# Gating and summing three mixer branches head by head inside the delta stage

## The chip, the cores and the metric

The kernel runs on one core of one Trainium2 chip. It is one program launched once, and its time is the device time of that launch in microseconds (us). The engines are called PE (the matrix engine), DVE (the vector engine), ACT (the scalar engine), POOL (GpSimd) and SP (the queue that issues the DMAs). PSUM is the memory that PE writes its products to; SBUF is the memory that all engines work in; the arrays with a name that ends in `_dram` lie in the chip's main memory.

## What is computed

The program computes two blocks on one sequence of 1024 tokens with 1024 channels, in float32. The first block (two attention layers with Fourier and pooling parts) is untouched here. The second block is a hybrid mixer with three branches, and an MLP behind it. Cut to what matters:

```python
proj = h @ w_in        # split into a_q, a_f, a_i, a_g, b_..., c_qkv, c_a, c_b, c_g, merge
o_a = gated_linear_attention(q_a, k_a, a_i, log_f_a)                 # 8 heads of 128
y_a = rmsnorm(o_a, hgrn_onorm) * silu(a_g)
o_b = gated_linear_attention(q_b, k_b, b_v, log_f_b)                 # 4 heads of 256
y_b = rmsnorm(o_b, gla_onorm) * silu(b_g)
qkv = silu(causal_short_conv(c_qkv, gdn_conv))
log_a_c = -exp(gdn_a_log) * softplus(c_a + gdn_dt_bias)
beta_c = sigmoid(c_b)
o_c = gated_delta_rule(l2norm(q_c) / sqrt(128), l2norm(k_c), v_c, log_a_c, beta_c)   # 8 heads of 128
y_c = rmsnorm(o_c, gdn_onorm) * silu(c_g)
g = sigmoid(merge)                                                    # three times 1024 columns
y = g[0] * y_a + g[1] * y_b + g[2] * y_c
x = x + rmsnorm(y @ w_out, ln_mix_post)
x = x + rmsnorm(squared_relu_mlp(rmsnorm(x, ln_mlp_pre), w_up, w_down), ln_mlp_post)
```

The kernel writes the sigmoid as (tanh(z/2) + 1)/2, with the half in the branch's gain.

## The kernel before

The second block is a row of stages with a barrier between them. In the profiled execution they lie as follows.

- `seven_products` (to 2838 us) makes all projections. A group of 1024 columns is 16 tiles of 128x512: PE multiplies (L980), ACT applies silu or tanh on the way out of PSUM, and SP stores the tile to `pt_dram` (channels by tokens) or `pn_dram` (tokens by channels). In the three groups of branch gates (a_g, b_g, c_g) POOL also multiplies each tile by the branch's norm gain before it is stored (L1165). The three merge groups are tanh alone, and POOL has no part in them.
- `gated_linear` (2842 to 3192 us) does branches a and b: 12 heads with 8 tiles of 128 tokens each, 96 tiles in one loop over `m`. ACT takes a small product out of PSUM in each tile (L2335), and PE's recurrence waits for it. The normed heads go to `o_dram[0]` and `o_dram[1]`.
- `gated_delta` (3198 to 3590 us) does branch c. First the gates of all heads are made from small arrays: a sum on DVE, sigmoid, exp, abs, exp and log on ACT, three small operations on DVE, and then two PE products with the triangular table (L3034). After it comes a loop over `h` from 0 to 8. Iteration h solves head h's chunk system (PE products of 64x64 blocks with a DVE mask and a DVE update in each of six levels, `masked` and `updated`), runs head h-1's recurrence, and prepares head h+1's queries and keys. POOL's part of an iteration, in this order: `first_turned(h)` (L2876, L2878), `decayed_queries(h)` (L2868), `causal_decay(h+1)` (L2863), `roots(h+1)` (L2851 to L2855, the inverse norms of the next head's queries and keys, which DVE's `normed(h+1)` at L2937 waits for), and `output_roots(h-1)` (L55 to L59, which ACT's `norm(h-1)` at L2781 waits for). An iteration's order is fixed on each engine by the code, and the engines meet only at semaphores. SP stores head h to `o_dram[2]` (the `oc_dram` of the profile) once `norm(h)` is done.
- `closing` (from 3594 us) merges, multiplies by `w_out`, norms, and goes on to the MLP. The merge works on 8 row tiles of 128 tokens. For each, SP loads nine blocks of 128x1024: three branches, their gates and their merge factors. DVE's `merge(t)` (L3718 to L3727) does eight operations of 128x1024 to give `y`; PE turns `y` (L3453) and multiplies it by `w_out` (L3458); then the norms follow. DVE's `merge(t+2)` stands between the norm operations of the tiles in progress. The four blocks of `w_up` for the MLP are loaded at t = 5.

All waits are counted semaphores, and nothing plans the order at run time. The functions that the change touches and what calls them, with the line numbers of the profile:

## Time and profile before

| what | us |
|---|---|
| median of 3 timed runs | 4416.27 (4415.55 to 4417.66) |
| the profiled execution's own time | 4427.55 |
| its span | 4425.8 |
| PE busy | 4057.0 (92%) |
| DVE busy | 2735.1 (62%) |
| ACT busy | 1845.4 (42%) |
| POOL busy | 777.1 (18%) |
| DMA | mean 124 GB/s, 547 MB |

The profiled execution took 11.3 us more than the median of the timed runs. Times of instructions are from the one profiled execution and count from the start of its span. PE is busy for 92% of it, but the share is a mean over stages: in the product stages PE is always busy, and the change touches the places between them. A row of an engine's timeline gives the start, the duration, the engine, the line, the operation with its names, and in brackets the time the engine had been idle before, with the one that released it.

### The profile page before, as it was taken

The page shows a single profiled execution, that of the slowest core. Times are in us where ns is not written, and L with a number is a line of the kernel's source. Part 1 is how long each engine was busy: PE and PEld are TensorE (multiplying, and loading weights), DVE is VectorE, ACT ScalarE, POOL GpSimd, SP SyncE. Part 2 cuts the span into 40 slices and gives each one's busy share as a digit, 9 for nine tenths or more (in the row PEclk, how much of TensorE's full clock was granted, in tenths as well). Part 3 has the DMA queues.
Part 4 walks back from the last instruction along what each step waited for, and adds up shares of the span by engine and source line. Part 5 has one row for each costly group of instructions (what it writes and reads, how often), then busy time and mean ns, then how long its engine had stood idle before and what let it go on. Part 6 is the DMA issues. An engine that isn't in the chain of part 4 may idle for free. (4 is left out here: it accounts for less than half of the span.)

```text
span 4425.8 us, 65769 instructions
## 1 busy us (share of the span) xinstructions
PE 4057.0 (92%) x25919; PEld 3160.6 (71%) x25919; DVE 2735.1 (62%) x3538; ACT 1845.4 (42%) x3370; POOL 777.1 (18%) x855
## 2 busy tenths in 40 slices
PE   8999889979997998999999999899779968999997
PEld 1788667758875776788788788666478844787786
DVE  1513677752167775556657777588656655656789
ACT  0412365542135553225633344466555523433533
POOL 0200400020040002000100220187423312222001
PEclk9999999989998998999999999899999989999998
DMA  7525421134232114134534444323231157224332
GB/s 261 175 105 168 140 70 46 51 126 151 103 129 99 51 44 146 67 128 146 196 116 171 160 157 176 117 92 107 97 118 64 40 205 266 81 105 157 110 124 81
DMA packets 274323, 547.01 MB, mean 124 GB/s; under 512 B 35961, under 2 KB 72153, under 8 KB 273773
## 3 DMA queue, kind: packets, MB, share of 16 engines
q1 hardware_dynamic: 274032, 543.05, 35.2%
q8 instruction: 193, 3.16, 0.3%
q14 instruction: 98, 0.79, 0.1%
HBM read 377.75 MB, written 165.23 MB: 123 GB/s over the span
## 5 line engine op out<-in xcount | busy, mean ns | idle before, releaser
L314 PE MATMUL p_ps<-p_wh,hi 128*128 128x512 f32 x896 | 352.7, 394 | 6.9 <-DVE p_wl L482 6.9
L1214 DVE TENSOR_TENSOR p_tl<-spare,p_th 128x1024 fp32r<-128x1024 f32 x156 | 196.9, 1263 | 250.9 <-ACT p_th L1032 250.9
L314 PE MATMUL p_ps<-p_wl,hi 128*128 128x512 f32 x896 | 350.7, 391 | 0.0
L314 PE MATMUL p_ps<-p_wh,lo 128*128 128x512 f32 x896 | 350.5, 391 | 0.0
L1032 ACT CAST p_th<-spare 128x1024 fp32r<-128x1024 f32 x156 | 163.6, 1049 | 420.6 <-PE p_ps L980 420.5
L980 PE MATMUL p_ps<-p_th,p_xh 128*128 128x512 f32 x784 | 306.5, 391 | 8.6 <-DVE p_tl L1214 8.6
L980 PE MATMUL p_ps<-p_th,p_xl 128*128 128x512 f32 x784 | 305.8, 390 | 0.0
L980 PE MATMUL p_ps<-p_tl,p_xh 128*128 128x512 f32 x784 | 305.7, 390 | 0.0
L980 PE MATMUL p_ps<-p_xh,p_th 128*128 128x512 f32 x672 | 265.3, 395 | 2.1 <-DVE p_tl L1214 2.1
L980 PE MATMUL p_ps<-p_xh,p_tl 128*128 128x512 f32 x672 | 264.0, 393 | 0.0
L980 PE MATMUL p_ps<-p_xl,p_th 128*128 128x512 f32 x672 | 263.7, 392 | 0.0
L482 DVE TENSOR_TENSOR p_wl<-p_raw,p_wh 128x2048 fp32r<-128x2048 f32 x40 | 91.5, 2292 | 245.0 <-ACT p_wh L406 245.0
L1165 POOL TENSOR_TENSOR p_stg<-p_stg,onorm 128x512 f32<-128x512 f32 x48 | 73.7, 1570 | 728.9 <-ACT p_stg L1043 728.9
L314 PEld LDWEIGHTS p_ps<-p_wh,hi 128*128 128x128 f32 x896 | 169.4, 189 | 42.9 <-DVE p_wl L482 6.5
L314 PEld LDWEIGHTS p_ps<-p_wh,lo 128*128 128x128 f32 x896 | 169.5, 189 | 35.7
L314 PEld LDWEIGHTS p_ps<-p_wl,hi 128*128 128x128 f32 x896 | 169.6, 189 | 34.7
L406 ACT CAST p_wh<-p_raw 128x2048 fp32r<-128x2048 f32 x40 | 76.1, 1908 | 259.3 <-PE p_ps L314 245.6
L1994 ACT COPY a_pT<-a_ps 128x512 f32<-128x512 f32 (+1 forms) x200 | 96.2, 511 | 198.2 <-PE a_ps L1929 196.4
L980 PEld LDWEIGHTS p_ps<-p_th,p_xh 128*128 128x128 f32 x784 | 147.6, 188 | 42.6 <-DVE p_tl L1214 11.8
L1941 PEld LDWEIGHTS a_ps<-v,a_pT 128*128 128x128 f32 x1312 | 164.3, 200 | 15.0 <-ACT a_pT L1994 10.3
L1941 PE MATMUL a_ps<-v,a_pT 128*128 128x128 f32 x1312 | 167.6, 284 | 6.5 <-ACT a_pT L1994 6.5
L980 PEld LDWEIGHTS p_ps<-p_th,p_xl 128*128 128x128 f32 x784 | 147.5, 188 | 30.7
(493 smaller groups left out, 10479.0 us busy)
## 6 DMA issues: line engine op xcount, KB each, us to landing
spare<-w_in SPq DMA_DIRECT2D x56, 1024.0 KB, 5.8
p_raw<-w_in SPq DMA_DIRECT2D x40, 1024.0 KB, 5.8
pn_dram<-p_stg SPq DMA_DIRECT2D x128, 256.0 KB, 2.1
p_dram<-p_stg SPq DMA_DIRECT2D x112, 256.0 KB, 2.0
pt_dram<-p_stg SPq DMA_DIRECT2D x104, 256.0 KB, 2.4
m_w<-w_mod SPq DMA_DIRECT2D x12, 2048.0 KB, 12.9
zm_ogm<-pn_dram SPq DMA_DIRECT2D x48, 512.0 KB, 10.2
p_rows<-pt_dram SPq DMA_DIRECT2D x36, 512.0 KB, 3.7
```

Source lines behind the costliest of these rows:

```text
L314: mm = pe.matmul(ps[:, u, :], lhsT, rhs, start=(kk == 0 and q == 0), stop=(kk == KD - 1 and q == 2))
L406: act.copy(wh[:, kh], raw[:, kh]).then_inc(s_wh[kh], 1)
L482: dve.tensor_tensor(wl[:, kh], raw[:, kh], wh[:, kh], ALU.subtract).then_inc(s_wl[kh], 1)
L980: mm = pe.matmul(ps[:, bank + j, :], lhsT, rhs, start=(kk == 0 and e == 0), stop=(kk == KH - 1 and e == 2))
L1032: act.copy(th[:, g % 2], (R11, T, R21, R12, R22, R11, R21)[i][:, 2 * u:2 * u + 2]).then_inc(s_hi, 1)
L1165: pool.tensor_tensor(x, x, gain.unsqueeze(1).to_broadcast([P, CH // n, n]), ALU.mult).then_inc(s_gn, 1)
L1214: dve.tensor_tensor(tl[:, g % 2], (R11, T, R21, R12, R22, R11, R21)[i][:, 2 * u:2 * u + 2], th[:, g % 2], ALU.subtract).then_inc(s_lo, 1)
L1941: mm = pe.matmul(tp(1)[:, 0:P], pT[:, k, :], C.v_sb[:, k0 + k, h * DV:(h + 1) * DV], start=(k == 0), stop=(k == nk - 1))
L1994: act.copy(pT[:, first:first + count, :].rearrange("p a b -> p (a b)"), tp(q % 2)[:, 0:count * P]).then_inc(s_tc, 1)
```

## The change

Four things are changed. First, POOL adds 1 to each of the 48 tiles of the merge groups in `seven_products`, and the tile's store waits for it. Second, the small arrays that delta's gates are made from, and the first two heads' rows, are loaded while `gated_linear` runs, and ACT and DVE make the gates between its tiles 85 and 89 of 96; the delta stage then begins with the two products of L3034. Third, the gating and summing are done per head in the delta stage. The 64 KB per partition that held `w_out` (called `spare`) hold eight blocks of 128x1024: four for gates and merge factors (`TG`), two for branch a's head, in which the sum grows (`OA`), and two for the gate of c (`GC`). SP loads eight column blocks of 512 KB per head, in pieces of 512 bytes. POOL multiplies and adds them in `factors` (six operations) and applies the result to the normed head in `gather` (two operations). The sum goes to `o_dram[2]`. Fourth, `merge(t)` and its 72 loads are gone from `closing`: SP loads the eight row tiles of `y` at once, and the loads of `w_up` move from t = 5 to t = 2.

The core of the diff:

```diff
+                if isinstance(gain, float):
+                    for k in range(16):
+                        pool.wait_ge(s_act, n_act[q] + k + 1)
+                        x = stg[:, (PLAIN + k) % SG, :]
+                        pool.tensor_scalar(x, x, 1.0, None, ALU.add).then_inc(s_gn, 1)
...
+        GATES = M - 11
...
+            for h in range(2):
+                for part in range(3):
+                    r0 = T_C + part * D + h * P
+                    sp.dma_start(C.conv[:, h, part], C.pt_dram[r0:r0 + P, :]).then_inc(C.s_cv[h], 16)
...
+                if m == GATES:
+                    act.wait_ge(s_dt, 80)
+                    act.activation(C.d_sc[:, 3].rearrange("p h c -> p c h"), C.ab[:, :, C_HEADS:2 * C_HEADS], ACT.Sigmoid)
+                elif m == GATES + 1:
+                    act.wait_ge(s_u, 1)
+                    act.activation(ea[:], al[:, 0], ACT.Exp)
+                    act.activation(gl[:], gu[:], ACT.Abs)
+                    act.drain()
+                    act.activation(gl[:], gl[:], ACT.Exp, scale=-1.0)
+                elif m == GATES + 2:
+                    act.drain()
+                    act.activation(gl[:], gl[:], ACT.Ln, bias=1.0).then_inc(s_abs, 1)
...
+        cv, sq = C.conv, C.squares
+        TG, OA, GC = [C.gates[:, b] for b in range(4)], [C.gates[:, 4 + b] for b in range(2)], [C.gates[:, 6 + b] for b in range(2)]
...
             def stores(h):
-                sp.wait_ge(s["o_normed"], h + 1)
+                sp.wait_ge(s["gathered"], h + 1)
...
+            def first_factors(h):
+                c = h * CK
+                done = STEPS * (h - 1)
+                for b, (rows, c0), step in ((0, (C.pn_dram, N_AG + c), 4), (3, (C.pn_dram, N_BG + c), 3), (2, (C.o_dram[1], c), 5), (1, (C.pn_dram, N_M + c), 6)):
+                    if h > 0:
+                        sp.wait_ge(s["multiplied"], done + step)
+                    sp.dma_start(TG[b], columns(rows, c0)).then_inc(s_tg[b], 16)
+                if h > 1:
+                    sp.wait_ge(s["gathered"], h - 1)
+                sp.dma_start(OA[h % 2], columns(C.o_dram[0], c)).then_inc(s_oa[h % 2], 16)
+                sp.dma_start(GC[h % 2], columns(C.pn_dram, N_CG + c)).then_inc(s_gc[h % 2], 16)
+
+            def second_factors(h):
+                for b, j, step in ((0, 1, 1), (1, 2, 2)):
+                    sp.wait_ge(s["multiplied"], STEPS * h + step)
+                    sp.dma_start(TG[b], columns(C.pn_dram, N_M + j * D + h * CK)).then_inc(s_tg[b], 16)
...
+                if h > 0:
+                    second_factors(h - 1)
                 if h + 2 < H:
                     load(h + 2)
-                if h + 2 < H:
                     load_rows(h + 2)
+                if h == H - 1:
+                    sp.wait_ge(s["tokens"], 3 * H)
+                    sp.wait_ge(s["sums"], H)
+                    sp.dma_start(C.w_out[:], ins["w_out_2"][0].rearrange("(k p) n -> p k n", p=P)).then_inc(C.s_w_out, 16)
+                if 0 < h < H:
+                    first_factors(h)
                 if h >= 2:
                     stores(h - 2)
-            for h in range(H - 2, H):
-                stores(h)
+            stores(H - 1)
...
+            def factors(h):
+                a = OA[h % 2]
+                pool.wait_ge(s_oa[h % 2], 16 * (h // 2 + 1))
+                pool.wait_ge(s_tg[0], 16 * (2 * h + 1))
+                pool.tensor_tensor(a, a, TG[0], ALU.mult).then_inc(s["multiplied"], 1)
+                pool.drain()
+                pool.wait_ge(s_tg[1], 16 * (2 * h + 1))
+                pool.tensor_tensor(a, a, TG[1], ALU.mult).then_inc(s["multiplied"], 1)
+                pool.wait_ge(s_tg[2], 16 * (h + 1))
+                pool.wait_ge(s_tg[3], 16 * (h + 1))
+                pool.tensor_tensor(TG[2], TG[2], TG[3], ALU.mult).then_inc(s["multiplied"], 1)
+                pool.drain()
+                pool.wait_ge(s_tg[0], 16 * (2 * h + 2))
+                pool.tensor_tensor(TG[2], TG[2], TG[0], ALU.mult).then_inc(s["multiplied"], 1)
+                pool.drain()
+                pool.tensor_tensor(a, a, TG[2], ALU.add).then_inc(s["multiplied"], 1)
+                pool.wait_ge(s_gc[h % 2], 16 * (h // 2 + 1))
+                pool.wait_ge(s_tg[1], 16 * (2 * h + 2))
+                pool.tensor_tensor(GC[h % 2], GC[h % 2], TG[1], ALU.mult).then_inc(s["multiplied"], 1)
+
+            def gather(h):
+                pool.wait_ge(s["o_normed"], h + 1)
+                pool.drain()
+                pool.tensor_tensor(o[:, h % 2], o[:, h % 2], GC[h % 2], ALU.mult)
+                pool.drain()
+                pool.tensor_tensor(o[:, h % 2], o[:, h % 2], OA[h % 2], ALU.add).then_inc(s["gathered"], 1)
...
                 if h + 1 < H:
                     causal_decay(h + 1)
+                if 0 < h < H:
+                    factors(h - 1)
+                if h + 1 < H:
                     roots(h + 1)
+                if h >= 2:
+                    gather(h - 2)
+                if h == H - 1:
+                    factors(H - 1)
                 if h > 0:
                     output_roots(h - 1)
 
...
+            dve.wait_ge(s["o_normed"], H)
+            dve.wait_ge(s["multiplied"], STEPS * H)
+            last = o[:, (H - 1) % 2]
+            dve.tensor_tensor(last, last, GC[(H - 1) % 2], ALU.mult)
+            dve.drain()
+            dve.wait_ge(s["gathered"], H - 1)
+            dve.tensor_tensor(last, last, OA[(H - 1) % 2], ALU.add).then_inc(s["gathered"], 1)
...
-            pe.wait_ge(s["tables"], 80)
-            pe.wait_ge(s["gates"], 1)
...
+                sp.dma_start(y[:, t, :], C.o_dram[2][t * P:(t + 1) * P, :]).then_inc(s_y[t], 16)
...
-            def merge(t):
-                b = t % 2
-                for j in range(NJ):
-                    dve.wait_ge(s_in[j][b], 48 * (t // 2 + 1))
-                    dve.scalar_tensor_tensor(g(b, j), mg(b, j), 1.0, g(b, j), ALU.add, ALU.mult)
-                    dve.drain()
-                    if j == 0:
-                        if t >= 2:
-                            dve.wait_ge(s_T, t - 1)
-                        dve.tensor_tensor(y[:, b], g(b, j), o(b, j), ALU.mult)
-                    else:
-                        dve.tensor_tensor(g(b, j), g(b, j), o(b, j), ALU.mult)
-                        dve.drain()
-                        e = dve.tensor_tensor(y[:, b], y[:, b], g(b, j), ALU.add)
-                e.then_inc(s_y, 1)
...
-        C.w_out = spare[:].rearrange("p (k n) -> p k n", k=KD)
+        C.gates = spare[:].rearrange("p (b c n) -> p b c n", b=8, c=NCK)
```

Three places in the order of the instructions. The first is POOL in one iteration of the delta loop. Before, with `d_er` the decayed queries, `d_DT` the causal decay, `d_rs` the roots of the next head, and `d_ro` the roots of the output:

```order
L2876 TENSOR_TENSOR d_XY<-d_MT,d_pairs 64x512 x2
L2878 TENSOR_TENSOR d_XY<-d_turned,d_XY 128x512
L2868 TENSOR_TENSOR d_er<-d_eb,d_qkT 128x1024
L2863 TENSOR_TENSOR d_DT<-d_DT,d_causal 128x1024
L2851 TENSOR_TENSOR d_rs<-d_ss,n_eps 128x16
L2853 TENSOR_TENSOR d_rs<-d_rs,minus_half 128x16
L2855 TENSOR_SCALAR d_rs<-d_rs 128x8
L55 TENSOR_TENSOR d_ro<-d_so,n_eps 128x8
```

The same stretch of POOL now, from the causal decay on:

```order
L2913 TENSOR_TENSOR d_DT<-d_DT,causal 128x1024
L2934 TENSOR_TENSOR spare<-spare 128x1024
L2937 TENSOR_TENSOR spare<-spare 128x1024
L2940 TENSOR_TENSOR spare<-spare 128x1024
L2943 TENSOR_TENSOR spare<-spare 128x1024
L2945 TENSOR_TENSOR spare<-spare 128x1024
L2948 TENSOR_TENSOR spare<-spare 128x1024
L2901 TENSOR_TENSOR d_rs<-d_ss,n_eps 128x16
L2903 TENSOR_TENSOR d_rs<-d_rs,minus_half 128x16
L2905 TENSOR_SCALAR d_rs<-d_rs 128x8
L2953 TENSOR_TENSOR d_o<-d_o,spare 128x1024
L2955 TENSOR_TENSOR d_o<-d_o,spare 128x1024
```

Six operations of 128x1024 have come between the causal decay and the roots of the next head, and two between these and the roots of the output.

The second place is ACT in the last tiles of `gated_linear`, where `g_kd` is the small product that PE's recurrence waits for. Before:

```order
L2335 COPY g_kd<-g_pko 128x128
L2372 ACTIVATE g_sq,g_ss<-g_pko 128x256
L2373 COPY spare<-g_pko 128x256
L2335 COPY g_kd<-g_pko 128x128
L2372 ACTIVATE g_sq,g_ss<-g_pko 128x256
```

Now:

```order
L2396 COPY spare<-g_pko 128x256
L2403 ACT_TABLE_LOAD
L2403 ACTIVATE d_sc<-ab 128x8x8
L2358 COPY g_kd<-g_pko 128x128
L2395 ACTIVATE g_sq,g_ss<-g_pko 128x256
L2396 COPY spare<-g_pko 128x256
L2406 ACT_TABLE_LOAD
L2406 ACTIVATE g_ea<-g_al 128x8
L2407 ACTIVATE g_gl<-g_gu 128x64
L2409 ACTIVATE g_gl<-g_gl 128x64
L2358 COPY g_kd<-g_pko 128x128
```

The gates' activations and their table loads, which stood at the start of the delta stage, now stand between two tiles' `g_kd` copies.

The third place is SP at the start of `closing`, where `zm_y` are the row tiles of the sum and `zm_xr` the rows of the residual:

```order
L3402 DMA zm_y<-oc_dram 128x1024 x2
L3439 DMA zm_ypost<-ln_mix_post 128x1024
L3408 DMA zm_xr<-x_dram 128x1024 x2
L3402 DMA zm_y<-oc_dram 128x1024 x6
L3412 DMA xm_dram<-zm_xr 128x1024
L3408 DMA zm_xr<-x_dram 128x1024
L3420 DMA zu_raw<-w_up 128x4x512 x4
```

Where nine loads stood ahead of each row tile there is now one, and all eight are issued at the start.

## Rows read from the trace of the kernel before

**Rows 1.** Busy time by stretch: the delta loop, and the merge part of closing

```profile
core 0: us, PE busy (x) PEld busy (x) DVE busy (x) ACT busy (x) POOL busy (x), PEclk, DMA share, GB/s
...
3250.00:3590.00 340.00, 310.15 (x5456) 282.17 (x5450) 205.96 (x350) 172.87 (x526) 106.03 (x80) 1.00 0.16 52
3615.00:3757.00 142.00, 129.46 (x358) 64.02 (x359) 87.31 (x70) 46.22 (x91) 26.24 (x39) 0.92 0.79 299
```

**Rows 2.** Timeline at the start of the delta stage: POOL, PE, ACT

```profile
3198.26 0.95 POOL L2843 MEMSET d_Y<- 64x1024 f32 x1 [9.27 <-POOLq L68]
...
3209.59 0.66 PE L3034 MATMUL d_ps<-d_gg,d_causal 128*128 128x64 f32 x2 [23.86 <-DVE d_gg L2903]
...
3204.97 1.28 ACT L2717 ACT_TABLE_LOAD   x1
```

**Rows 3.** Timeline of ACT and PE in one of the last tiles of gated_linear

```profile
3157.76 0.27 ACT L2335 COPY g_kd<-g_pko 128x128 f32<-128x128 f32 x1 [0.48 <-PE g_pko L2530]
...
3158.29 0.65 PE L2556 MATMUL g_pko<-g_S,g_X 128*64 128x256 f32 x4
```

**Rows 4.** Timeline of PE at the first product after a group with POOL, and without

```profile
2604.16 0.50 PE L980 MATMUL p_ps<-p_th,p_xh 128*128 128x512 f32 x1 [3.03 <-DVE p_tl L1214]
...
2681.23 0.50 PE L980 MATMUL p_ps<-p_th,p_xh 128*128 128x512 f32 x1 [0.61 <-DVE p_tl L1214]
```

**Rows 5.** Timeline of POOL in one iteration of the delta loop, and three later

```profile
3412.65 3.34 POOL L2868 TENSOR_TENSOR d_er<-d_eb,d_qkT 128x1024 f32<-128x1024 f32 x1
...
3428.22 0.22 POOL L2851 TENSOR_TENSOR d_rs<-d_ss,n_eps 128x16 f32<-128x16 f32 x1 [9.91 <-DVE d_ss L2932]
...
3431.67 0.24 POOL L2855 TENSOR_SCALAR d_rs<-d_rs 128x8 f32<-128x8 f32 x1 [0.16 <-issue]
...
3539.93 2.35 POOL L2868 TENSOR_TENSOR d_er<-d_eb,d_qkT 128x1024 f32<-128x1024 f32 x1
```

**Rows 6.** Timeline of DVE, ACT and PE in the same iteration

```profile
3411.75 2.02 DVE L2928 TENSOR_TENSOR d_DB<-d_DT,d_beta_row 128x1024 f32<-128x1024 f32 x1
...
3433.85 2.35 DVE L2937 TENSOR_TENSOR d_qk<-d_qk,d_rs 128x1024 f32<-128x1024 f32 x2
...
3434.26 2.45 ACT L2781 ACTIVATE d_o<-d_o,d_ro 128x128 f32<-128x128 f32 x8
...
3437.04 0.33 PE L3115 MATMUL d_ps<-d_Pm,d_XY 64*64 64x64 f32 x4 [0.64 <-DVE d_Pm L2959]
```

**Rows 7.** DMA issues by array: KB each, median us to landing

```profile
g_v<-pn_dram SPq DMA_DIRECT2D x7, 512.0 KB, 7.4
...
oa_dram<-spare SPq DMA_DIRECT2D x8, 512.0 KB, 3.4
```

**Rows 8.** PE after a short wait, and busy time of the stretch behind it

```profile
2212.78 0.50 PE L980 MATMUL p_ps<-p_xh,p_th 128*128 128x512 f32 x1 [2.13 <-DVE p_tl L1214]
...
2213.00:2216.00 3.00, 3.00 (x9) 2.38 (x9) 3.00 (x2) 0.00 (x0) 0.00 (x0) 0.59 0.97 290
```

**Rows 9.** Timeline of ACT: the norms of the last heads but two, but one, and last

```profile
3558.34 2.45 ACT L2781 ACTIVATE d_o<-d_o,d_ro 128x128 f32<-128x128 f32 x8
...
3579.51 2.45 ACT L2781 ACTIVATE d_o<-d_o,d_ro 128x128 f32<-128x128 f32 x8
...
3587.74 2.44 ACT L2781 ACTIVATE d_o<-d_o,d_ro 128x128 f32<-128x128 f32 x8 [2.51 <-POOL d_ro L59]
```

**Rows 10.** Closing: timeline of SP and PE, and PE's waits (us, times, longest)

```profile
3593.84 0.33 SPq L3330 DMA_DIRECT2D zm_ogm<-pn_dram  x1
...
3611.74 1.97 PE L3453 MATMUL z_ps<-ident,zm_y 128*128 128x128 f32 x8 [27.07 <-DVE zm_y L3727]
...
3675.25 1.97 PE L3453 MATMUL z_ps<-ident,zm_y 128*128 128x128 f32 x8 [5.23 <-DVE zm_y L3727]
...
PE z_ps L3453 <- DVE zm_y L3727: 39.4, 4, 27.1
```

**Rows 11.** Busy time of the stretch behind the wait at 3675.25

```profile
3675.00:3679.00 4.00, 3.75 (x17) 3.75 (x18) 2.70 (x3) 1.05 (x2) 0.00 (x0) 0.50 1.03 415
```

More of the change, by code:

```diff
@@ L2642, in gated_delta @@
         ps = st.enter_context(nc.psum_tensor("d_ps", [P, 8, CH], F32))
-        names = ("tables", "u", "abs", "gates", "cumulated", "exps", "scalars", "scalars_final", "b_rows", "rows_turned", "rows_taken", "rows_stored", "b_row_loaded", "beta_row_loaded", "turned", "decay", "eb_rows", "causal",
+        names = ("cumulated", "exps", "scalars", "scalars_final", "b_rows", "rows_turned", "rows_taken", "rows_stored", "b_row_loaded", "beta_row_loaded", "turned", "decay", "eb_rows", "causal",
                  "tokens", "qk_taken", "qk_squared", "v_beta", "sums", "rs", "qk_normed", "kparts",
@@ L2646, in gated_delta @@
                  "XY", "XY_ready", "P", "P_taken", "w", "w_taken",
-                 "v_new", "v_new_taken", "o", "o_taken", "o_rs", "o_normed", "S", "S_ready")
+                 "v_new", "v_new_taken", "o", "o_taken", "o_rs", "o_normed", "S", "S_ready",
+                 "multiplied", "gathered")
         s = {n: sem(n) for n in names}
         s_st = [sem(f"head_stored{b}") for b in range(2)]
-        s_cv = [sem(f"convolved_loaded{b}") for b in range(2)]
+        s_cv = C.s_cv
+        s_tg = [sem(f"factor{b}_loaded") for b in range(4)]
+        s_oa = [sem(f"first_output_loaded{b}") for b in range(2)]
+        s_gc = [sem(f"third_gate_loaded{b}") for b in range(2)]
+        STEPS = 6
         block = st.enter_context(nc.Block())
@@ L2990, in state @@
                                                  ALU.mult, ALU.add).then_inc(s["S_ready"], 1)
-            gates()
             cumulated()
@@ L3240, in closing @@
         xh, xl = (xh0, xh1, xh2, xh3, xh4, xh5, xh6), (xl0, xl1, xl2, xl3, xl4, xl5, xl6)
-        o, g, mg = (lambda b, j, i=i: ogm[:, b, i, j, :] for i in range(3))
         R11, R12, R21, R22 = (raw[:, b] for b in range(4))
@@ L3259, in closing @@
         s_post = sem("merge_gain_loaded")
-        s_in = [[sem(f"branch{j}_loaded{b}") for b in range(2)] for j in range(NJ)]
+        s_y = [sem(f"y_loaded{t}") for t in range(NT)]
         s_x = [sem(f"x_loaded{b}") for b in range(2)]
         s_xst = [sem(f"merged_rows_stored{b}") for b in range(2)]
-        s_y = sem("y_ready")
         s_T = sem("y_turned")
@@ L3371, in _ @@
             load_x(1)
+            for t in range(2, NT):
+                load(t)
             for t in range(NT):
-                if t + 2 < NT:
-                    sp.wait_ge(s_y, t + 1)
-                    load(t + 2)
-                if t == NT - 3:
-                    sp.wait_ge(s_y, NT - 1)
+                if t == 2:
                     for b in range(4):
@@ L3956, in second_block @@
         C.normed = spare[:, B_HEADS * SEQ:].rearrange("p (b c n) -> p b c n", b=2, c=NCK)
-        C.w_out = spare[:].rearrange("p (k n) -> p k n", k=KD)
+        C.gates = spare[:].rearrange("p (b c n) -> p b c n", b=8, c=NCK)
+        C.s_cv = [nc.alloc_semaphore(f"d_convolved_loaded{b}") for b in range(2)]
         with fresh_semaphores(nc):
@@ L3974, in second_block @@
                                + [token(C_G, N_CG, **silu(2)), token(A_G, N_AG, **silu(0))]
-                               + [token(MERGE + D * i, N_M + D * i, ACT.Tanh) for i in range(3)],
+                               + [token(MERGE + D * i, N_M + D * i, ACT.Tanh, 1.0) for i in range(3)],
                                list(zip(C.onorm, ("hgrn_onorm_2", "gla_onorm_2", "gdn_onorm_2"))))
+            work = sb("work", [P, KD * D], F32, s4)
+            C.conv, C.squares = work[:, 0:6 * SEQ].rearrange("p (b q t) -> p b q t", b=2, q=3), work[:, 6 * SEQ:].rearrange("p (q c n) -> p q c n", q=2, c=NCK)
+            C.w_out = work[:].rearrange("p (k n) -> p k n", k=KD)
+            C.d_causal, C.d_turned, C.d_pairs = sb("causal", [P, CK], F32, s4), sb("turned", [P, LEVELS, CK // 2], F32, s4), sb("pairs", [P, CK // 2], F32, s4)
+            C.d_gg, C.d_sc = sb("d_gg", [P, C_HEADS, NCK], F32, s4), sb("d_sc", [P, 5, C_HEADS, NCK], F32, s4)
             gated_linear(C)
```

102 lines of the change are left out of this document (40 added, 62 removed).

## The prediction

> **What bounds the kernel now.** I read the page's busy shares first: PE is busy for 92% of the span, so a change can only win where PE stands still or runs at half clock. Then I read the windows by stage. In the delta loop PE is busy for 310 of 340 us, though with many small products that wait for one another in turn across PE, DVE and ACT; POOL is busy for 106 us there and DMA moves 52 GB/s. In the merge part of closing DMA is at 0.79 and PE's clock at 0.92 [rows 1]. Three places bound there, by the timelines and PE's waits. At the start of delta PE's first product is released by DVE 11.3 us after the barrier (3198.26 to 3209.59) [rows 2]. At the start of closing PE waits 27.1 us for `y`, and for `y` 39.4 us in four waits altogether [rows 10]. In the delta loop it is the chain of the six levels, which DVE serves in order: what DVE must wait for between two levels, PE waits for too (its wait behind `masked` is 0.64 us at 3437.04) [rows 6]. DVE's `normed(h+1)` stands between two levels, and it waits for POOL's roots.
>
> **The change part by part.** Signs are against the profiled execution of 4427.55 us, which is 11.3 above the median of the runs; at the end that is taken off.
>
> *Delta's start.* The gates are made by then, so PE's L3034 can start at the barrier: −11.3 (3209.59 − 3198.26) [rows 2]. The exponential's table load that follows lies beside the two products, as before. Bounds −9 and −11.3.
>
> *The gates in the gated tiles.* ACT gets three inserts, each a table load of 1.28 [rows 2] and 0.3 to 0.7 of small activations, ahead of a `g_kd` copy: 1.6, 2.0 and 1.6. ACT has 0.48 us of idle time before that copy, and PE reaches its own wait for it 0.26 after the copy ends (3158.29 against 3157.76 + 0.27) [rows 3]. So of each insert up to 0.74 is covered: 0.9 + 1.3 + 0.9 = +3.0. Bounds 0 (if ACT runs further ahead) and 5.2 (no cover).
> The Trainium skill, ScalarE: Activation LUTs, What ACT_TABLE_LOAD costs, adds to the load itself a drain of the pipeline of about as much again. The rows show the next activation right behind the load, so the trace does not show such a drain; by the page the three inserts would cost about 4 us more.
>
> *Plus 1 on 48 merge tiles.* After a group in which POOL works on the tiles PE waits 3.03 us at the next group's first product, after one without 0.61 [rows 4]. The merge groups now have POOL too, but with one input and not two, so I take +1 for each of three group ends: +3. Bounds 0 and 7.3 (the whole 2.42 three times).
>
> *One iteration of the delta loop.* `decayed_queries` ends at 3412.65 + 3.34 = 3415.99, the causal decay takes 2.35 as 128x1024 does alone (3539.93), so POOL is free at 3418.3; the roots wait 9.91 us for DVE's sums, until 3428.22, and end at 3431.91 [rows 5]. Now six operations stand there: 6 × 2.35 + 4 drains of 0.16 = 14.7, to 3433.1. The roots take 3.7, to 3436.8. DVE came to `normed` at 3433.85 (it had been in the level before) [rows 6]: it is late by 2.9. That is the first part of the cost; the 9.91 us of cover are used up, and 4.8 are missing.
> The second part is the gather. It stands right behind the roots, and its head's norm on ACT was done at about 3436.7 (3434.26 + 2.45) [rows 6]. So POOL's first multiply starts beside DVE's first `normed` operation. The rows show that the two engines exclude each other on such operations: L2868 took 3.34 where alone it takes 2.35, since it began while DVE's L2928 ran until 3413.77, and L2928 took 2.02 against 2.35/2 for an operation of its kind [rows 5, 6]. DVE's second `normed` then waits for POOL's whole multiply: +2.35. Bounds 0 and 4.7 (both gather operations). Together DVE reaches the next `masked` 5.2 us late, and PE with it.
> The Trainium skill, SBUF — State Buffer, Who interferes with whom, says that a DVE operation with two inputs in SBUF and a GpSimd operation that reads SBUF hold one lock in turn, each for its whole instruction. The rows agree; by that rule the second `normed` pays the full POOL operation, and were it not so the iteration would cost what the first part does.
> The third part is the clock. PE's idle time in one level becomes 2 to 3 us twice. After a wait of 2.13 us PE's granted clock over the next 3 us was 0.59, so mostly at the lower of its two levels, 1.2 GHz [rows 8]. A stretch at half clock lasted 3 to 4 us at the least [rows 8, 11] and loses half of its PE time. I take 4.6 us at half clock, so +2.3; bounds 0 and 3.4.
> The first head pays only about +1. For iterations 2 to 6 the sum is 5 × (2.9 + 2.35 + 2.3) = 5 × 7.5 = 37.5, with the first +38.5. Bounds: 5 × 2.9 + 1 = 15 and 5 × (2.9 + 4.7 + 3.4) + 1 = 56.
>
> *The loads of the factors.* Eight column blocks per head, of 512 KB in 512-byte pieces, 4 MB per head on a queue that moves 52 GB/s [rows 1]. The merge factor of b is issued when `factors`' first step is done, 5 us before its use. A store of the same shape lands after 3.4, `g_v` (same shape, third in a row of loads) after 7.4 [rows 7]. I take 4.2, nearer to the first since it is issued alone: hidden. The other end costs 7.4 − 4.8 = 2.6 per head, × 6 = 16, and goes into the range.
>
> *The end of the delta stage.* POOL ends `decayed_queries(7)` at 3542.3 [rows 5], factors(6) at 3557.0. gather(5) waits for norm(5), 3558.34 + 2.45 [rows 9], and ends at 3565.8. Only then is the block of branch a loaded for head 7 (4.2): factors(7) runs from 3570 to 3584.7. The roots of head 6's output stand behind it (2.4): 3587.1, where norm(6) had begun at 3579.51 [rows 9]. gather(6) after norm(6), to 3594.5; roots of head 7 to 3596.9; norm(7) 2.45; then DVE's two operations, 2.4: 3601.9 against 3590.2 before (3587.74 + 2.44) [rows 9]. This is +11.7. Bounds 6 (the load is early and ACT passes) and 18 (the lateness of the earlier iterations does not overlap with it).
>
> *Closing.* y's first tile is now one load, issued at 3593.84 and landed an estimated 3.9 later (half a us over the 3.4 of a store of this size [rows 7], since four other loads are issued with it; the far end is 7.4): the first turn can begin at 3597.7, and began at 3611.74 [rows 10]: −14.0. The other three waits for `y` go: 39.4 − 27.1 = −12.3 [rows 10]. After such a wait PE ran at a clock of 0.50 for the next 4 us [rows 11], which alone loses 2.0; with its way back up I take 3.3, for two of the waits: −6.6. What is late next is ACT's and DVE's part of the norms; DVE sheds 64 operations of 1.2 us, most of the 87 us that it was busy here [rows 1], so DVE is not what comes next. Sum −32.9. Bounds −14 and −36.
>
> *Sum.* −11.3 + 3.0 + 3.0 + 38.5 + 11.7 − 32.9 = +12.0. Own time 4427.55 + 12.0 = 4439.6; less 11.3 it is **4428 us**.
>
> **The rivals.**
> A, on the other side: the delta loop hides half of it. Place: `normed` on DVE against POOL's gather. If DVE issues both `normed` operations before the gather gets in, the loop costs only the 2.9 per iteration and no clock, 15 in all, and the sum is −11.5: 4405. For it: DVE's rows x2 stand back to back, and the gather has a wait and a drain ahead of it. Against it: L2928 and L2868 took turns. It decides at whether the gather's first multiply begins before or after the second `normed`. Chance 0.25.
> B: the factor loads are late. +16 on the sum: 4444. For it: `g_v` at 7.4. Against: the queue is nearly empty at 52 GB/s. Chance 0.15.
> C: closing does not win. If the norms' chain or the loads of `w_up`, brought forward, pace it, only the −14 remains: +19 on the sum, 4447. For it: DMA at 0.79 in this stretch; against: 72 of its loads are gone. Chance 0.05.
> D: POOL's lateness is hidden altogether, since the roots' lateness only fills DVE's waits for PE. Then only the tail and the small terms stand: −11.3 + 6 + 1 + 11.7 − 32.9 = −25.5, or 4391. Against: 4.8 us are missing on a chain whose links each wait for the last. Chance 0.10.
> That the change does not do what it says is open only for the merge: the nine loads and eight operations per tile are gone from the code, so I give it nothing.
>
> **How the numbers follow.** My forecast, 4428, has 0.45. What a measurement of this kernel can tell from no change is 0.2%, 8.8 us: 4407.4 to 4425.1. Forecast, with its own range of 4416 to 4440: slower 0.30, within 0.13, faster 0.02. A: faster 0.15, within 0.09, slower 0.01. B and C: slower 0.20. D: faster 0.10. Together faster 0.27, same 0.22, slower 0.51. The range reaches from just under A, **4401**, to over C, **4450**, and leaves out D and the far end of B.
>
> **What would show it.** In the changed profile: L3034's PE product at the barrier; three table loads in the gated tiles with waits of PE of about 1 us behind; in a delta iteration POOL's roots starting behind six 128x1024 operations and not after an idle time, DVE waiting about 3 us for `d_rs` before `normed`, its second `normed` operation behind the gather's first, an iteration period of 49 to 50 us against 42.4 ((3539.93 − 3412.65)/3 [rows 5]), and a PE clock under 1.00 in the loop; a first turn in closing 4 us after the barrier and no PE wait for `zm_y` behind it. The prediction is wrong if the period stays under 46, if `factors` waits for DMA, or if PE's waits in closing come back on other names.

## The result, and the profile after

| | before | changed |
|---|---|---|
| median of 9 timed runs each | 4417.02 us (4415.55 to 4423.97) | 4431.97 us (4421.38 to 4436.55) |
| ratio of the two | | 1.0029, 95% interval 1.0020 to 1.0038 |
| span of the profiled execution | 4425.8 us | 4419.6 us |

The changed kernel is slower by 0.3%, some 13 us (4417 × 0.0029). The profiled executions do not show it: the one of before lies 10.5 us above its median (4427.55), the one of the changed kernel is the quickest of its nine (4421.38). So spans are not compared here, but stretches between two instructions that both kernels have. The difference of 6.2 us between the spans divides like this (times in us; PE's starts, and for the loop POOL's `d_er` operation, L2868 before and L2918 after):

| stretch | before | changed | difference |
|---|---|---|---|
| start to the first product of the token groups (code unchanged) | 2056.2 | 2042.4 | −13.8 |
| from there to the last product of the stage | 777.7 | 779.1 | +1.4 |
| to the first product of `gated_linear` | 8.8 | 12.3 | +3.5 |
| to the last norm of `gated_linear` | 346.3 | 349.3 | +3.0 |
| that norm's end to delta's first product | 17.3 | 6.0 | −11.3 |
| to `d_er` of head 0 | 36.7 | 36.6 | −0.1 |
| `d_er` of head 0 to head 7 | 293.6 | 324.2 | +30.6 |
| `d_er` of head 7 to the first turn of closing | 71.8 | 71.7 | −0.1 |
| first turn to the first product of the MLP | 153.5 | 134.2 | −19.3 |
| to the end (code unchanged) | 660.6 | 660.5 | −0.1 |

The first row is code that nothing touched; the rows below it add up to +7.7 before rounding, which is what the change costs in this pair of executions. The loop varies: in the profiled executions of four later kernels with the same loop it took 327.3 to 328.7 us, 3 to 4.5 more than here. The −0.1 between `d_er` of head 7 and the first turn is the rest of two large terms, +13.7 and −13.8, which are taken apart below.

The start of delta, by the timelines of PE and ACT (columns as in the rows of before). It answers to [rows 2, 3]:

```profile
3192.42 0.66 PE L3112 MATMUL d_ps<-d_gg,causal 128*128 128x64 f32 x2 [12.57 <-PEq L68]
...
3148.24 1.28 ACT L2403 ACT_TABLE_LOAD   x1
3149.53 0.32 ACT L2403 ACTIVATE d_sc<-ab 128x64 f32<-128x64 f32 x1
3149.70 0.27 ACT L2358 COPY g_kd<-g_pko 128x128 f32<-128x128 f32 x1
3151.34 0.39 ACT L2395 ACTIVATE g_sq<-g_pko 128x256 f32<-128x256 f32 x1 [1.38 <-PE g_pko L2605]
```

PE no longer waits for DVE's `d_gg`; it starts when the barrier lets it. The price is in the lines of ACT: the table load and the sigmoid stand before the `g_kd` copy and push it back, while ACT's idle 1.38 us come only after that copy, where they cover nothing.

One iteration of the delta loop, POOL and then DVE, which answers to [rows 5, 6]:

```profile
3376.41 2.37 POOL L2945 TENSOR_TENSOR spare<-spare 128x1024 f32<-128x1024 f32 x1 [0.16 <-issue]
3378.73 2.38 POOL L2948 TENSOR_TENSOR spare<-spare 128x1024 f32<-128x1024 f32 x1
3381.07 0.22 POOL L2901 TENSOR_TENSOR d_rs<-d_ss,n_eps 128x16 f32<-128x16 f32 x1
...
3384.52 0.24 POOL L2905 TENSOR_SCALAR d_rs<-d_rs 128x8 f32<-128x8 f32 x1 [0.16 <-issue]
3385.14 3.09 POOL L2953 TENSOR_TENSOR d_o<-d_o,spare 128x1024 f32<-128x1024 f32 x1 [0.38 <-ACT d_o L2832]
3388.37 3.14 POOL L2955 TENSOR_TENSOR d_o<-d_o,spare 128x1024 f32<-128x1024 f32 x1
...
3384.79 4.52 DVE L3010 TENSOR_TENSOR d_qk<-d_qk,d_rs 128x1024 f32<-128x1024 f32 x2 [2.59 <-POOL d_rs L2905]
```

The roots have no idle time before them now; POOL comes to them from the sixth factor operation, and DVE waits 2.59 us. Its two `normed` operations take 4.52 where they took 2.35, since the gather's first multiply has begun behind the first of them. Four of the five steady iterations look like this and take 48.7 to 49.7 us (in the four later executions with the same loop all five do); the iteration before them has no gather and takes 45.6 (before 44.7). One iteration is different:

```profile
3434.79 3.34 POOL L2953 TENSOR_TENSOR d_o<-d_o,spare 128x1024 f32<-128x1024 f32 x1 [1.26 <-ACT d_o L2832]
...
3433.56 2.36 DVE L3010 TENSOR_TENSOR d_qk<-d_qk,d_rs 128x1024 f32<-128x1024 f32 x2 [1.72 <-POOL d_rs L2905]
```

Here ACT's norm was 1.26 us late, so the gather missed the gap between DVE's two operations, and `normed` took 2.36. The iteration took 45.1 us. The granted clock of PE differs too. The first window lies around the two waits of the slow iteration shown above, the second around those of this one:

```profile
core 0: us, PE busy (x) PEld busy (x) DVE busy (x) ACT busy (x) POOL busy (x), PEclk, DMA share, GB/s
3385.00:3392.00 7.00, 2.94 (x42) 2.71 (x44) 5.20 (x4) 1.01 (x1) 6.23 (x2) 0.68 1.01 268
3434.00:3441.00 7.00, 5.24 (x94) 4.63 (x94) 5.49 (x11) 2.89 (x10) 5.69 (x2) 1.00 0.92 256
```

The clock was 0.68 over the 7 us with waits of PE of 2.28 and 2.99 us, and 1.00 where the waits were 1.40 and 0.82. Over whole iterations, first one of the kernel before, then three of the changed kernel, of which the last is the odd one:

```profile
3412.65:3455.07 42.42, 40.15 (x708) 36.76 (x707) 27.31 (x46) 24.35 (x72) 15.16 (x12) 1.00 0.24 77
```

```profile
3311.33:3360.91 49.58, 43.53 (x707) 39.77 (x706) 29.55 (x46) 24.48 (x72) 35.38 (x20) 0.90 0.50 150
3360.91:3409.71 48.80, 42.02 (x708) 38.53 (x708) 29.56 (x46) 24.36 (x72) 35.42 (x20) 0.93 0.50 152
3409.71:3454.78 45.07, 40.70 (x708) 36.99 (x707) 27.40 (x46) 24.47 (x72) 34.85 (x21) 1.00 0.55 165
```

The end of the stage, POOL, PE and DVE:

```profile
3585.44 2.34 POOL L2934 TENSOR_TENSOR spare<-spare 128x1024 f32<-128x1024 f32 x1 [6.39 <-DMA spare<-oa_dram]
...
3605.20 0.79 PE L3224 MATMUL d_ps<-d_S,d_er 128*128 128x128 f32 x2 [4.40 <-ACT d_o L2841]
...
3614.61 1.23 DVE L3105 TENSOR_TENSOR d_o<-d_o,spare 128x1024 f32<-128x1024 f32 x1 [7.00 <-ACT d_o L2832]
3615.91 1.23 DVE L3108 TENSOR_TENSOR d_o<-d_o,spare 128x1024 f32<-128x1024 f32 x1
```

`factors(7)` waits 6.39 us for its first load, and the roots, ACT and PE queue behind it. That load can only be issued when `gather(5)` has freed its block (at 3579.08). The stage ends 64.0 us after `d_er` of head 7 (3617.14 − 3553.17), and ended 50.3 after it before (3590.18 − 3539.93, [rows 5, 9]). Closing, PE's turn and its waits, which answer to [rows 10]:

```profile
3624.89 1.97 PE L3521 MATMUL z_ps<-ident,zm_y 128*128 128x128 f32 x8 [16.01 <-DMA zm_y<-oc_dram]
```

```profile
PE z_ps L3534 <- ACT zm_xs L3630: 5.3, 1, 5.3
```

The first turn comes 7.75 us after the stage's last operation (21.6 before), and there is no wait for `zm_y` behind it. The one long wait that is left in the stretch is that for `zm_xs` at its end, which was 5.3 us before too.

### The profile page after: what moved, and what is told of

Same layout as the page of the kernel before. It is cut to its first block and busy times, and to the rows that moved or that the text cites. A ratio compares the mean times of both kernels' runs of the same rounds, so it can differ in the third digit from the quotient of the medians.

```text
span 4419.6 us, 65839 instructions
## 1 busy us (share of the span) xinstructions
PE 4050.5 (92%) x25919; PEld 3160.0 (71%) x25919; DVE 2674.1 (61%) x3476; ACT 1845.3 (42%) x3370; POOL 995.8 (23%) x965
## 5 line engine op out<-in xcount | busy, mean ns | idle before, releaser
L980 PEld LDWEIGHTS p_ps<-p_tl,p_xh 128*128 128x128 f32 x784 | 147.6, 188 | 30.6
```

The lines of the kernel that those rows point to most:

```text
L980: mm = pe.matmul(ps[:, bank + j, :], lhsT, rhs, start=(kk == 0 and e == 0), stop=(kk == KH - 1 and e == 2))
```

## The experiments

All were timed against the kernel before on the same chip. Ratios are to that kernel; the changed kernel itself has 1.0029.

**The gather behind normed.**

```diff
+                if h + 1 < H:
+                    pool.wait_ge(s["qk_normed"], 2 * (h + 2))
                 if h >= 2:
                     gather(h - 2)
```

> The changed kernel with one wait more: POOL's gather of head h-2 begins only when DVE has done both normed operations of head h+1. Theory (three parts per iteration of the delta loop: the roots are 2.9 us late, the gather makes the second normed wait 2.2 us, and the two waits together bring PE to half clock for about 2): the second and the third part go. Every iteration 2 to 6 becomes like the one in the profile of the changed kernel in which the gather happened to come late (45.1 us instead of 49), so 4 or 5 times 4 us less: 4412 to 4416 us. Rival 1 (the lateness of the roots alone brings the half clock, the gather costs nothing of its own): nothing gained, 4430 us. Rival 2 (POOL's queue is the bound, a later gather delays the roots of the output): slower, 4435 or more.

Measured 4412.9 us, 0.9992 (0.9983 to 1.0001). Iterations take 45.5 to 46.3 us. POOL and DVE of one of them:

```profile
3390.44 0.24 POOL L2905 TENSOR_SCALAR d_rs<-d_rs 128x8 f32<-128x8 f32 x1 [0.16 <-issue]
3393.25 2.35 POOL L2953 TENSOR_TENSOR d_o<-d_o,spare 128x1024 f32<-128x1024 f32 x1 [2.57 <-DVE d_qk L3012]
...
3390.71 2.36 DVE L3012 TENSOR_TENSOR d_qk<-d_qk,d_rs 128x1024 f32<-128x1024 f32 x2 [2.58 <-POOL d_rs L2905]
```

POOL is told to wait, and the whole is 0.37% faster than the changed kernel: the lateness of 2.58 us is still there, and the 4.52 has become 2.36. Both rivals fall. The clock did not come back altogether: behind the one long wait that is left, of 2.27 us, a window of 4 us was granted 0.62, and a whole iteration 0.96:

```profile
3366.84:3413.13 46.29, 41.67 (x708) 38.25 (x708) 27.41 (x46) 24.34 (x72) 33.89 (x21) 0.96 0.53 161
```

**The factors divided around the roots.**

```diff
                 if 0 < h < H:
-                    factors(h - 1)
+                    first_four(h - 1)
                 if h + 1 < H:
                     roots(h + 1)
+                    pool.wait_ge(s["qk_normed"], 2 * (h + 2))
+                if 0 < h < H:
+                    last_two(h - 1)
                 if h >= 2:
                     gather(h - 2)
```

> The changed kernel with POOL's six factor operations divided: four ahead of the roots of the next head, where POOL was idle for 9.9 us before, and two together with the gather behind DVE's normed. Theory: the roots are on time, normed is alone, the clock stays up, and an iteration takes 42.4 to 43 us: 6 us less in each of five, 4400 us. Rival 1 (the column loads of 4 MB per head, or the operations as such beside DVE's, slow the loop): the iteration stays at 45 or more, 4412 us or more. Rival 2 (what is put behind normed now makes the roots of the output and first_turned late): period 44 to 45, 4410 us.

Measured 4393.5 us, 0.9942 (0.9929 to 0.9956): 0.6% faster than the kernel before. The five steady iterations take 42.4 to 42.8 us, as in the kernel before, and the loop 294.4 us (293.6 before). POOL and DVE:

```profile
3374.22 0.22 POOL L2901 TENSOR_TENSOR d_rs<-d_ss,n_eps 128x16 f32<-128x16 f32 x1 [0.24 <-DVE d_ss L3015]
...
3377.66 0.24 POOL L2905 TENSOR_SCALAR d_rs<-d_rs 128x8 f32<-128x8 f32 x1 [0.16 <-issue]
3382.38 2.35 POOL L2952 TENSOR_TENSOR spare<-spare 128x1024 f32<-128x1024 f32 x1 [4.48 <-DVE d_qk L3020]
...
3379.85 2.35 DVE L3020 TENSOR_TENSOR d_qk<-d_qk,d_rs 128x1024 f32<-128x1024 f32 x2
```

The four operations fill POOL's former idle time of 9.91 us [rows 5] to 0.24. All the operations and all the loads are still there; only their places differ. So neither the loads nor the sum of POOL's work cost the loop anything.

**Late or contended, apart.** The divided kernel without its wait, so that POOL's operations run beside `normed` while the roots are on time.

```diff
                 if h + 1 < H:
                     roots(h + 1)
-                    pool.wait_ge(s["qk_normed"], 2 * (h + 2))
```

> The kernel with the divided factors (four ahead of the roots, two behind) without the wait for DVE's normed: the roots are on time, but POOL's 128x1024 operations run beside both normed operations. With the changed kernel (late roots and contention, 49), the one in which the gather waits (late roots alone, 45.5 to 46.3 us per iteration) and the divided one (neither, 42.4) this makes a square. Theory (POOL and DVE hold a lock in turn for whole operations): normed takes 4.7 us and not 2.4, an iteration 44.6 to 46 us, the whole 4405 to 4411 us. Rival 1 (contention only mattered because the chain was late already): period 42.4 to 43 and 4394 us. Rival 2 (with several POOL operations in a row both normed operations lose one each): 47 or more.

Measured 4418.8 us, 1.0009 (0.9999 to 1.0019), 8 us above the expected time, though the steady iterations, 46.0 to 46.2 us, are at most 0.2 over the expected. The expected time left something out: the iteration ahead of them has no gather, but the last two factor operations run beside its `normed` too, and it took 48.9 us against 44.7 before. So the loop took 316.4 us, 22.8 more than before, and the rest of the change is worth −22.9 (7.7 − 30.6), which gives 4417. With the others this fills a square, in us per steady iteration:

| | roots on time | roots late |
|---|---|---|
| POOL keeps clear of `normed` | 42.4 | 45.5 to 46.3 |
| POOL beside `normed` | 46.0 to 46.2 | 48.3 to 49.8 (23 of 25; the others 45.1 and 51.3) |

The means against 42.4: lateness alone costs 3.5, contention alone 3.7, both 6.6. The 25 iterations are those of the changed kernel and of the four later ones with its loop. DVE and POOL of a contended iteration of this kernel, and then the whole of it:

```profile
3383.85 3.37 DVE L3019 TENSOR_TENSOR d_qk<-d_qk,d_rs 128x1024 f32<-128x1024 f32 x1
...
3382.80 3.33 POOL L2955 TENSOR_TENSOR spare<-spare 128x1024 f32<-128x1024 f32 x1
3386.30 3.13 POOL L2960 TENSOR_TENSOR d_o<-d_o,spare 128x1024 f32<-128x1024 f32 x1 [0.16 <-issue]
```

```profile
3361.05:3407.15 46.10, 41.54 (x708) 38.11 (x707) 29.93 (x46) 24.36 (x72) 35.69 (x20) 0.96 0.54 161
```

Each side takes longer by what the other holds: DVE's operation of 1.2 us takes 3.37, POOL's of 2.35 takes 3.33.

**The loads without the work.** All loads, waits and semaphores stay; `factors` and `gather` work on one column of each head, so this kernel leaves out nearly all of the gating and summing. DVE's two operations on the last head stay as they are.

```diff
+            small = lambda ap: ap[:, :, 0:1]
...
-                pool.tensor_tensor(a, a, TG[0], ALU.mult).then_inc(s["multiplied"], 1)
+                pool.tensor_tensor(small(a), small(a), small(TG[0]), ALU.mult).then_inc(s["multiplied"], 1)
...
```

> The changed kernel in which POOL's factor and gather operations work on one column of each head instead of 128, with all loads, waits and semaphores kept: the gating and summing of the branches is left out but for that column (and the last head's two operations on DVE). Theory: the delta loop is back at 42.4 us per iteration (31 us less in all) and about 10 us of the stage's end go, so 4390 us. Rival (the loads are what slows the loop and its end): the period stays over 44, and the time over 4405 us. The difference to before is then what the rest of the change is worth: by the theory -27 us (-11 for the start, +3 for the inserts, +5 for the merge tiles, -33 in closing, and 5 to 8 at the end of the delta stage for loads).

Measured 4382.7 us, 0.9929 (0.9915 to 0.9943). The steady iterations take 42.4 us, and from `d_er` of head 7 to the first turn it is 60.2 us against 71.7. POOL, ACT and DVE at the stage's end:

```profile
3554.81 0.22 POOL L2945 TENSOR_TENSOR spare<-spare 128x8 f32<-128x8 f32 x1 [5.01 <-DMA spare<-pn_dram]
...
3567.85 2.44 ACT L2832 ACTIVATE d_o<-d_o,d_ro 128x128 f32<-128x128 f32 x8 [2.51 <-POOL d_ro L59]
...
3570.33 1.23 DVE L3107 TENSOR_TENSOR d_o<-d_o,spare 128x1024 f32<-128x1024 f32 x1 [6.31 <-ACT d_o L2832]
3571.63 1.23 DVE L3110 TENSOR_TENSOR d_o<-d_o,spare 128x1024 f32<-128x1024 f32 x1
```

The last norm ends 50.2 us after `d_er` of head 7 (3570.29 − 3520.06), against 50.3 in the kernel before, although POOL waited 5.01 us for one of head 7's loads. What comes after it are DVE's two operations, 2.6 us. So of the 13.7 us that the stage's end became longer, 11.1 are POOL's work and what waits for it, 2.6 are DVE's two operations, and in this kernel the loads themselves cost nothing. The rest of the change is worth 31 us (4417 × 0.0071) with these 2.6 us in it, a little more than expected.

**The merge tiles as a sigmoid.**

```diff
-            for on, _ in gains:
-                pool.tensor_scalar(on[:], on[:], 0.5, None, ALU.mult)
-            pool.drain()
...
-                               + [token(MERGE + D * i, N_M + D * i, ACT.Tanh, 1.0) for i in range(3)],
+                               + [token(MERGE + D * i, N_M + D * i, ACT.Sigmoid) for i in range(3)],
```

> The changed kernel in which ACT writes the merge tiles as a sigmoid straight away, so that POOL's 48 additions of 1 and its 0.5 on the branch gains are gone. Theory (the additions cost 1.4 us inside the product stage and 3.5 at its end, where the last store waits for POOL): 5 us less, 4427 us. Rival 1 (the difference there is drift between two executions): 4432. Rival 2 (the sigmoid needs another activation table than the tanh beside it): one or more table loads of 1.28 us, same or slower.

Measured 4423.0 us, 1.0014 (1.0005 to 1.0023). The first line is PE's first product of `gated_linear` with the additions on POOL, the second the same without them:

```profile
2833.77 1.97 PE L2535 MATMUL g_px<-ident,spare 128*128 128x128 f32 x8 [11.38 <-ACT g_sums_r L2373]
```

```profile
2833.38 1.97 PE L2532 MATMUL g_px<-ident,spare 128*128 128x128 f32 x8 [7.94 <-ACT g_sums_r L2370]
```

11.38 becomes 7.94, as before the change (7.93). The 1.4 us inside the stage are gone as well (777.5 against 779.1, and 777.7 before). The intervals of this kernel and the changed one overlap, so by time alone it is only likely; the trace shows where it is.

**The inserts behind the copy.** The block with the three inserts on ACT, unchanged, stands behind `take_k(m + 2)` and not at the end of tile m.

```diff
                 if m + 2 < M:
                     take_k(m + 2)
+                if m == GATES:
...
-                if m == GATES:
...
```

> The changed kernel with the three inserts of delta's gates on ACT moved behind the g_kd copy of the next tile, where ACT waits 1.4 us for PE in every tile. Theory (each insert cost 1 us since it stood ahead of the copy that PE's recurrence waits for): the 3.0 us of the gated stage go, 4429 us; in the trace the time from the first g_px product to the last norm is 346.3 us as before, against 349.4. Rival (the table loads as such hold up ACT for longer than their record shows, or a tile's other work on ACT is needed as soon): still 349.

Measured 4426.6 us, 1.0020 (1.0011 to 1.0029), by time not to be told from the changed kernel. The stretch to the last norm took 347.3 us, but in the eight executions with the inserts in their old place it took anything from 346.9 to 350.0, so this length decides nothing. PE's wait in these tiles does, first changed, then this one:

```profile
PE g_pko L2601 <- issue: 3.4, 5, 1.2
```

```profile
PE g_pko L2601 <- issue: 0.7, 2, 0.5
```

It is 3.4 in all eight executions with the inserts in the old place, and 0.7 in all three with the new place and in the kernel before.

**The order at the stage's end.** The roots of head 6's output ahead of `factors(7)`, and those of head 7 ahead of `gather(6)`.

```diff
-                if h >= 2:
+                if 2 <= h < H:
                     gather(h - 2)
-                if h == H - 1:
-                    factors(H - 1)
                 if h > 0:
                     output_roots(h - 1)
+                if h == H - 1:
+                    factors(H - 1)
+                if h == H:
+                    gather(H - 2)
```

> The changed kernel with another order on POOL at the stage's end: the roots of head 6's output stand ahead of factors(7), and the roots of head 7's output ahead of gather(6). Theory (at the end the chain is factors(7), which waits 6.4 us for its first load, then the roots and norms that stand behind it; ACT waits 4.1 us and PE 4.4 us there): factors(7) still ends about 47 us after decayed_queries(7) begins, but the last roots follow at once and ACT and PE are done before: the last store is issued about 9 us earlier, 4423 us. Rival (the last load alone sets the end, and the six operations behind it): under 4 us less, since the order behind them does not matter, 4429 us.

Measured 4426.7 us, 1.0023 (1.0012 to 1.0033), by time alone not to be told from the changed kernel. From `d_er` of head 7 to the first turn it is 66.7 us against 71.7: 5.0, between the two expectations. POOL and DVE show why not 9:

```profile
3618.13 0.20 POOL L55 TENSOR_TENSOR d_ro<-d_so,n_eps 128x8 f32<-128x8 f32 x1 [2.69 <-ACT d_o L2841]
...
3626.49 1.23 DVE L3110 TENSOR_TENSOR d_o<-d_o,spare 128x1024 f32<-128x1024 f32 x1 [2.23 <-POOL d_o L2955]
```

POOL idles for 2.69 us before the last roots, and DVE's last operation then waits 2.23 us for `gather(6)`, which stands behind them and takes 5.8 us.

**The weights of the MLP late again.** `if t == 2:` back to `if t == 5:` for the loads of `w_up`.

> The changed kernel with one edit of closing undone: the four loads of w_up are issued at t = 5 again and not at t = 2. Theory (in closing PE is paced by its own work and the norms; the loads lie in empty queues either way): the time from the first turn to the first product of the MLP stays 134 us, the whole as the changed kernel. Rival (part of the gain in closing comes from the weights being there earlier, for the MLP's first splits): 2 to 5 us longer between these two.

Measured 4430.4 us, 1.0025 (1.0015 to 1.0036), and 134.4 us from the first turn to the MLP against 134.2: nothing, as the theory had it.

**All together.** The divided factors, the sigmoid, the inserts and the order at the end.

> All together: factors divided and behind normed, merge tiles as a sigmoid on ACT, the three inserts behind the g_kd copy, and the order at the stage's end. Theory: the terms add up, since they lie in different stages: 4393.5 for the divided factors, less 5 for the merge tiles, less 3 for the inserts, less 5 to 9 for the end: 4378 us, 0.9% under the kernel before. Rival (the gain at the stage's end is already in the divided version, whose POOL is not later than before): 4386 us.

Measured 4378.8 us, 0.9917 (0.9902 to 0.9932), the lowest median of all and as expected. The interval reaches from 4374 to 4387 us (of 4417), though, and does not exclude the rival. From `d_er` of head 7 to the first turn it took 69.3 us, where the divided factors alone took 71.2 and the order at the end alone 66.7: so here that order gave 1.8 us and not 5, as the rival had it for the most part. The same with `gather(6)` ahead of head 7's roots again:

> As the kernel with all together, but gather(6) stands ahead of the roots of head 7's output again. In the kernel with all together POOL sat idle for 4.95 us before these roots, and DVE's last operation then waited 2.2 us for gather(6). Theory: gather(6) fits into that idle time, the roots start no later, and DVE does not wait: 2 to 3 us less, 4376 us. Rival (the roots come 0 to 1 us later and take the gain back): 4378 to 4379 us.

Measured 4387.1 us on another chip, 0.9927 (0.9914 to 0.9941). From `d_er` of head 7 to the first turn it took 67.4 us, against 69.3: the 1.9 us are in the trace, but the whole shows no gain, and by time the two versions can't be told apart.

## Why the prediction was right

It gave 4428 us and slower; measured were 4432, or 4430 by the ratio (4417.02 × 1.0029). The mechanism was the forecast one; that the number came so near is in part luck, as the sizes below show. Step by step, with the lengths of the table and the experiments:

- *Delta's start*, −11.3: measured −11.3. *The inserts*, +3.0: +3.0 in this pair; the spread of that stretch over other executions is as large, but PE's wait of 2.7 us more is there in each. The activation follows its table load within 0.01 us (3148.24 + 1.28, 3149.53). The drain that the Trainium skill gives beside a load (ScalarE: Activation LUTs, What ACT_TABLE_LOAD costs), which would have made this term about 4 more by an estimate from the page's figure, does not show.
- *The merge tiles*, +3 as one per group end: measured +4.9, of which 3.5 at the end of the stage. I had spread evenly what lies for the larger part at the end, where the last store is waited for.
- *The delta loop*, +38.5: measured +30.6 in the profiled execution and +34 to +35 in four others with the same loop. The terms: lateness predicted 2.9, measured 2.59; contention predicted +2.35, measured 4.52 − 2.35 = 2.17. Clock predicted 2.3 per iteration, left for it at most 1.8 (6.6 − 2.6 − 2.2), so each of the three was somewhat too big. The clock term was near for a partly wrong reason. I had 4.6 us at the lower level, with half of it lost. The whole iterations were granted 0.90 or 0.93, which by my estimate is 10 or 7 us at the lower level (twice 0.10 × 49.58, twice 0.07 × 48.80): more time at half clock than I had, and less cost for each us of it. The rest is found by subtraction and need not be clock alone: the odd iteration, with a clock of 1.00 and a lateness of 1.72, was also 0.9 longer than that lateness explains (45.07 − 42.43 − 1.72). That odd iteration, where the norm on ACT came 1.26 us late, had rival A's mechanism. It is one of 25, so rival A was real for a single iteration and wrong as the rule.
- *The factor loads*, hidden: in the loop POOL waited 0.6 us for them in all. Rival B falls. The column loads took 5.9 us at the median (`pn_dram`, 37 loads), where I had 4.2, but POOL's waits show that the one needed soonest was there nearly always in the 5 us that it had. At the stage's end, where the exposed load was part of the sum, `factors` did wait for DMA, one of the three signs of being wrong that I had named.
- *The stage's end*, +11.7: measured +13.7. The load of head 7's first factor took 6.3 and not 4.2. Landings of `oa_dram` in the loop, and then at the stage's end, where the load of `w_out` stands ahead of head 7's other blocks:

```profile
spare<-oa_dram SPq DMA_DIRECT2D x6, 512.0 KB, 4.1
```

```profile
work<-w_out SPq DMA_DIRECT2D x1, 4096.0 KB, 15.6
...
spare<-oa_dram SPq DMA_DIRECT2D x1, 512.0 KB, 6.3
```

So 4.2 was right for the loop. In head 7's turn the blocks that are usually issued 10 us ahead of this load (3524.69 against 3535.10) are issued behind `w_out`, up to 2.7 us ahead of it (3576.40 against 3579.08), and are under way beside it. Whether that is the reason for the 6.3 no run tests.

- *Closing*, −32.9: measured −13.8 and −19.3, together −33.1. Rival C falls, also by the late weights, which changed nothing.
- Rival D (hidden altogether) falls with the divided kernel, which is 38 us faster than the changed one (0.9942 against 1.0029) for nothing but the order and one wait on POOL.

The sum of the measured terms is +7.7 in the profiled pair and +11 with a loop of the usual length, against +12.0 predicted. The errors of the loop (4 us too much) and of the merge tiles and the end (4 too little) cancelled, which is the luck in the number; each term by itself was within its bounds. The same sum for the experiments, with each one's own loop and end put in, gives 4412 for the waiting gather (measured 4412.9), 4394 for the divided factors (4393.5), 4417 for contention alone (4418.8), 4383 for the loads without the work (4382.7), 4424 for the sigmoid (4423.0), 4423 for the order at the end (4426.7), 4424 for the inserts (4426.6) and 4428 for the late weights (4430.4). So it is good to some 4 us.

What stays open: the stretch before the last product groups differed by 13.8 us between the two profiled executions with the same code. Over all twelve it ended between 2042.4 and 2056.2 us. Part of it lies in the granted clock: from 1800 to 2040 us, where PE has no idle time in either, it was 0.97 in the kernel before and 0.99 in the changed one, and from the stretch's first product (1812.3 and 1803.2) to its end PE took 4.7 us longer. Why it was granted less, no run says. All together should be at 4384 by the same sum (−22.9, −4.9, −3.0, +0.5 for the loop, −2.4 for the end) and its second version at 4382; they were at 4378.8 and 4387.1, 5 us to either side.

## What to carry to other kernels

Work that is moved onto an engine with idle time is free only where it stands in that idle time: the same eight operations per head made the loop 31 to 35 us longer in front of a short operation that others wait for, and less than 1 us when divided around it. When such work moves to POOL, look for what DVE does on SBUF alone at that moment, and make POOL wait for it; an added wait alone made the changed kernel 0.4% faster. And look for the queue behind the moved work at the end of a stage, where there is no next iteration to hide in.

## What the runs showed of the hardware

POOL's and DVE's 128x1024 operations on SBUF exclude each other in both directions: DVE's 1.2 us became 3.37, and POOL's 2.35 became 3.1 to 3.3. The times fit whole operations in turn: POOL's 3.09 began 0.35 us into DVE's first 1.2 (3385.14 against 3384.79), and its own 2.35 and the 0.85 that DVE had left make 3.2. DVE's operations with PSUM on one side kept their 0.69 us beside POOL's (3376.32, two in 1.28, beside L2945). The Trainium skill's page SBUF — State Buffer, section Who interferes with whom, has the exclusion of the two as an exclusive lock, and the rows agree. PE's clock held at 1.00 through waits of 1.40 and 0.82 us and fell to 0.62 over the 4 us behind one of 2.27; it was 0.68 over the 7 us around two of 2.28 and 2.99 us. Over a whole iteration of the delta loop it was 1.00 without such a wait, 0.96 with one or the other cause of lateness, and 0.90 to 0.93 with both.
